# An encoder block on eight cores: the order of the first token tiles, and the end of the last output tile

**Profiler page.** How to read it: one execution, slowest core, us unless ns; L and a number is a source line. 1 busy time by engine, 2 the same in 40 slices (tenths; PEclk the granted TensorE clock), 3 DMA queues, 4 the chain that set the end, 5 groups by cost and what they waited for, 6 DMA issues and landing times.

```text
span 1550.0 us, 34955 instructions; the slowest of 8 cores (1539.2 to 1550.0 us)
## 1 busy us (share of the span) xinstructions
PE 1497.8 (97%) x13457; PEld 960.2 (62%) x13696; DVE 547.9 (35%) x1179; ACT 806.5 (52%) x1167; POOL 122.3 (8%) x188
## 2 busy tenths in 40 slices
PE   5899999999999999999999999999999999999997
PEld 3445444666676776777767777677776776444443
DVE  4576435413322243223322242123421333233333
ACT  4553453455666566666666666656666567111111
POOL 1111122000000000000000100000000011000000
PEclk9999999999999999999999999999999999999999
DMA  9778988012011211201201421120120138344332
GB/s 213 211 197 191 257 205 203 20 22 47 10 22 24 54 22 22 49 10 41 48 9 22 78 54 22 22 49 11 41 49 9 22 61 163 132 156 163 149 150 109
DMA packets 30437, 129.39 MB, mean 83 GB/s; under 512 B 3762, under 2 KB 6210, under 8 KB 21570
## 3 DMA queue, kind: packets, MB, share of 16 engines
q0 software_dynamic: 12096, 44.05, 17.0%
q1 hardware_dynamic: 18180, 83.09, 15.6%
HBM read 154.39 MB, written 16.78 MB: 110 GB/s over the span
## 4 chain that ended last, share of the span: by engine, by line
PE 92%; DMA 3%; DVE 2%; issue 2%; ACT 0%; POOL 0%; DVEq 0%; SPq 0%; POOLq 0%; ACTq 0%
PE PS L559 27%; PE PS L592 15%; PE PS L534 15%; PE PS L744 14%; PE PS L579 14%; PE PS L505 5%; DMA MIX<-wkv 2%; DMA MIX<-x_own 2%; DVE MIX L952 1%; PE PS L471 1%; PE PS L528 0%; PE PS L521 0%; PE PS L566 0%; DVE MIX L968 0%; ACT PG L889 0%
## 5 line engine op out<-in xcount | busy, mean ns | idle before, releaser
L889 ACT ACTIVATE PG<-PS,SMALL 128x1024 bf16<-128x1024 f32 x512 | 570.1, 1114 | 374.7 <-PE PS L579 374.1
L559 PE MATMUL PS<-HN,WR 128*128 128x512 bf16 x1751 | 438.9, 379 | 2.5
L592 PE MATMUL PS<-V,PG 128*128 128x129 bf16 x4096 | 316.7, 220 | 1.9 <-ACT PG L889 1.8
L592 PEld LDWEIGHTS PS<-V,PG 128*128 128x128 bf16 x4096 | 267.1, 98 | 80.2 <-issue 3.8
L559 PEld LDWEIGHTS PS<-HN,WR 128*128 128x128 bf16 x1792 | 171.4, 98 | 191.9
L534 PEld LDWEIGHTS PS<-WQA,HN 128*128 128x128 bf16 x4096 | 245.9, 98 | 44.6
L534 PE MATMUL PS<-WQA,HN 128*128 128x128 bf16 x4096 | 264.6, 219 | 0.0
L744 PE MATMUL PS<-HN,MIX 128*128 128x512 bf16 x754 | 175.0, 379 | 0.7
L579 PE MATMUL PS<-OGQ,KT 128*128 128x512 bf16 x435 | 135.7, 379 | 4.0
L579 PE MATMUL PS<-QT,KT 128*128 128x512 bf16 x433 | 135.1, 379 | 4.2
L744 PEld LDWEIGHTS PS<-HN,MIX 128*128 128x128 bf16 x768 | 75.1, 98 | 90.6
(11 more groups left out here) (136 smaller groups left out, 1189.5 us busy)
## 6 DMA issues: line engine op xcount, KB each, us to landing
WR<-wcv POOLq DMA_DIRECT2D x28, 512.0 KB, 5.2
MIX<-x_oth SPq DMA_DIRECT2D x11, 1024.0 KB, 10.4
MIX<-x_own SPq DMA_DIRECT2D x10, 1024.0 KB, 8.7
WQA<-x_own SPq DMA_DIRECT2D x10, 1024.0 KB, 6.8
TAB<-tabq SPq DMA_DIRECT2D x32, 256.0 KB, 3.1
PG<-x_own SPq DMA_DIRECT2D x6, 1024.0 KB, 4.8
HN<-wout POOLq DMA_DIRECT2D x12, 512.0 KB, 11.7
WR<-x_own SPq DMA_DIRECT2D x6, 1024.0 KB, 4.8
```

The lines of the kernel that those rows point to most:

```text
L559: ins = pe.matmul(out=PS[:, conv_bank(n), :], lhsT=WC[w_home(wi)][:, kc, :], rhs=HN[:, b, kc, :], start=(kc == 0), stop=(kc == KC - 1))
L592: ins = pe.matmul(out=PS[:, 4 + qt // 2, (qt % 2) * 256:(qt % 2) * 256 + 129], lhsT=PT[e % 3][:, i, qt * 128:(qt + 1) * 128], rhs=V1[:, h ...
L889: act.activation(out=PT[e % 3], in_=PS[:, 2 * (e % 2):2 * (e % 2) + 2, :], func=AF.Exp, bias=NEGB, scale=1.0).then_inc(a_ex, 1)
```

**Timings so far.**

| What | us |
|---|---|
| median of 3 runs (lowest, highest) | 1548.23 (1547.62, 1742.54) |
| profiled execution, its own time | 1551.53 |
| its span, slowest core (core 0) | 1550.0 |
| spans of the other cores | 1539.2 to 1545.8 |
| TensorE busy, core 0 | 1497.8 (97%) |
| VectorE, ScalarE busy, core 0 | 547.9, 806.5 |

**Reference program.**

```python
def rmsnorm(x, g):
    xf = x.astype(jnp.float32)
    y = xf * lax.rsqrt(jnp.mean(xf * xf, axis=-1, keepdims=True) + EPS)
    return (y * g.astype(jnp.float32)).astype(x.dtype)

# x (4, 4096, 2048) f32; 8 query heads, 2 kv heads, head_dim 128, conv width 1024
hn = rmsnorm(h, norm_in[layer])
proj = jnp.einsum('bsd,de->bse', hn, w_in[layer])          # (B,S,6656)
q, k, v, g_attn, cb, cc, cx, g_conv = jnp.split(proj, split_idx, axis=-1)
attn = gqa_attention(q, k, v, q_norm[layer], k_norm[layer], tables) * jax.nn.silu(g_attn)
conv = short_conv(cb, cc, cx, conv_w[layer], conv_b[layer]) * jax.nn.silu(g_conv)
mixed = jnp.concatenate([attn, conv], axis=-1)             # (B,S,2048)
h = h + jnp.einsum('bse,ed->bsd', mixed, w_out[layer])
return rmsnorm(h, norm_final)
```

**Change tried.** Fronts: the halo front moves from number 4 to number 6, so own tiles 4 and 5 come ahead of it. VectorE, not ScalarE, copies the gain rows; it scales front f+1 before it copies front f into HN for the first fronts. The WKV quarters are started one by one as x tiles land, and convolution weights are started earlier. TensorE takes three transposes first, then quarter after quarter for the four tiles, then a convolution group between the next tiles. The gains on the second WKV start by quarters. In the last attention block the filling work is spread to later steps.

End: the last 512 columns of the last output tile become two groups of 256; the final gain is multiplied in before the norm is known; VectorE scales two quarters and ScalarE two, with stores from both queues.

```diff
-HALO = 4
+HALO = 6
-S1_COUNT = {4: 1, 5: 1, 17: 2, 18: 2, 19: 2}
+S1_COUNT = {3: 1, 4: 1, 17: 2, 18: 2, 19: 2}
+LAST = [(0, 512), (512, 1024), (1024, 1536), (1536, 1792), (1792, 2048)]
-        return 0 if s == 0 else min(n, 3 + s)
+        return min(n, s + 1) if s else 0
...
+                if f == 4:
+                    sp.wait_ge(d_wkv[1], 16)
                 if f == 5:
-                    sp.wait_ge(d_wkv[1], 16)
-                if f == 6:
-                    sp.wait_ge(d_wkv[3], 16)
+                    sp.wait_ge(d_wkv[2], 16)
+                if f == 7:
+                    wait_x(sp, 5)
...
             front_transposes(0)
             front_transposes(1)
+            front_transposes(2)
             kv_project(1, (0,))
-            front_transposes(2)
             kv_project(2, (0,))
-            kv_project(1, (1,))
-            kv_project(2, (1,))
-            kv_project(3, (0, 1))
             front_transposes(3)
+            kv_project(3, (0,))
             for i in range(1, 4):
+                kv_project(i, (1,))
+            kv_project(4, (0, 1))
+            for i in range(1, 5):
                 kv_project(i, (2,))
-            kv_project(4, (0, 1, 2))
-            front_transposes(4)
             for i in range(1, 5):
                 kv_project(i, (3,))
-            for f in range(4, NFR):
+            front_transposes(4)
+            conv_project(0, range(KC))
+            kv_project(5)
+            front_transposes(5)
+            conv_project(1, range(KC))
...
+            for b in range(4):
+                dve.wait_ge(s_gb, b + 1)
+                ch(dve.tensor_copy(out=GB[:, b * 512:(b + 1) * 512], in_=PS[:, b, :]))
+            ch_wait()
             front_ms(0)
             front_scale(0)
-            front_copy(0)
-            front_ms(1)
-            front_scale(1)
+            for f in range(1, 4):
+                front_ms(f)
+                front_scale(f)
+                front_copy(f - 1)
...
+            wait_x(pool, 0)
+            load_wkv(0)
             front_pow(0)
             wait_x(pool, 1)
-            for c in range(4):
-                pool.dma_start(out=WKV[:, 4 * c:4 * c + 4, :].rearrange("p k c -> p (k c)"),
-                               in_=wkv_d[c]).then_inc(d_wkv[c], 16)
+            load_wkv(1)
             front_pow(1)
+            wait_x(pool, 2)
+            load_wkv(2)
+            load_wkv(3)
+            front_pow(2)
+            front_pow(3)
+            load_conv(0)
...
+            act.wait_ge(p_opow, NOT)
+            act.wait_ge(v_xg, 5)
+            for i in range(2):
+                c = slice(1024 + i * 512, 1536 + i * 512)
+                act.activation(out=xo[:, c], in_=xo[:, c], func=AF.Copy, scale=RL[:, 7:8]).then_inc(a_yo, 1)
+                act.wait_ge(a_yo, i + 1)
+                act.dma_start(out=y[t * 128:(t + 1) * 128, c], in_=xo[:, c]).then_inc(d_y[t % 3], 16)
...
-            for db in range(4):
+            for db in (0, 1):
                 c = slice(db * 512, (db + 1) * 512)
-                dve.scalar_tensor_tensor(out=xo[:, c], in0=xo[:, c], scalar=RL[:, 7:8], in1=GFIN[:, c],
-                                         op0=ALU.mult, op1=ALU.mult).then_inc(v_yo, 1)
+                dve.tensor_scalar(out=xo[:, c], in0=xo[:, c], scalar1=RL[:, 7:8], scalar2=None,
+                                  op0=ALU.mult).then_inc(v_yo, 1)
```

More of the change, by code:

```diff
@@ L46 @@
 NCONV = len(CONV)
-S1_COUNT = {4: 1, 5: 1, 17: 2, 18: 2, 19: 2}
+S1_COUNT = {3: 1, 4: 1, 17: 2, 18: 2, 19: 2}
 S1_COUNT.update({f: 1 for f in list(range(8, 17)) + list(range(20, NFR))})
 S1_FIRST = {f: sum(S1_COUNT.get(i, 0) for i in range(f)) for f in range(-1, NFR)}
-S1_HALO = {5: 0, 23: 1}
+S1_HALO = {7: 0, 23: 1}
 XT_AT = {8: (0,), 9: (1,), 10: (2,), 11: (3,), 12: (4,), 13: (5,), 15: (6,), 16: (8, 9), 17: (7,)}
@@ L108, in conv_bank @@
     return seg_bank(k, 1 if i == 0 else i + 2)
-FIRST_HALVES = 7
+FIRST_HALVES = 6
 HALO_IN = {}
@@ L297, in build_program @@
         s_kv = sem("pe_kv")
+        s_kq = sem("pe_kv_quarter")
         s_kt = sem("pe_k_tr")
@@ L322, in build_program @@
         s_gb = sem("pe_gain_rows")
-        a_gb = sem("act_gain_rows")
         a_warm = sem("act_table")
@@ L346, in build_program @@
         v_yo = sem("dve_yo")
+        v_xg = sem("dve_out_gain")
+        a_yo = sem("act_yo")
         v_ch = sem("dve_chain")
@@ L416, in _ @@
             sp.dma_start(out=IDF, in_=ident_d).then_inc(d_id, 16)
-            for f in range(5):
+            for f in range(4):
                 load_x(f)
+            load_x(HALO)
             for dst, src in ((GQ[:, :], gq_d), (GK, gk_d), (CONVW, convw_d), (CONVB, convb_d)):
                 sp.dma_start(out=dst, in_=src).then_inc(d_const, 16)
+            load_tabk(0)
             sp.dma_start(out=GCOL, in_=gcol_d).then_inc(d_gcol, 16)
-            for f in range(5, NFR):
+            for f in range(4, NFR):
+                if f == HALO:
+                    continue
                 if f == NOT + 1:
@@ L429, in _ @@
                 load_x(f)
-                if f == 6:
-                    load_tabk(0)
                 if f == 7:
@@ L506, in kv_project @@
                                     start=(kc == 0), stop=(kc == KC - 1))
+                    if t == NOT - 1 and kc in (3, 7, 11):
+                        ins.then_inc(s_kq, 1)
                 if 3 in quarters:
@@ L654, in _ @@
             front_transposes(1)
+            front_transposes(2)
             kv_project(1, (0,))
-            front_transposes(2)
             kv_project(2, (0,))
-            kv_project(1, (1,))
-            kv_project(2, (1,))
-            kv_project(3, (0, 1))
             front_transposes(3)
+            kv_project(3, (0,))
             for i in range(1, 4):
+                kv_project(i, (1,))
+            kv_project(4, (0, 1))
+            for i in range(1, 5):
                 kv_project(i, (2,))
-            kv_project(4, (0, 1, 2))
-            front_transposes(4)
             for i in range(1, 5):
                 kv_project(i, (3,))
-            for f in range(4, NFR):
+            front_transposes(4)
[3 more added lines that the diff above has]
+            conv_project(1, range(KC))
+            pe.wait_ge(v_ht, 6)
+            k_transposes(0, 5)
+            kv_project(6)
+            pe.wait_ge(a_kt, 1)
+            front_transposes(6)
+            front_transposes(7)
+            kv_project(7)
+            for f in range(7, NFR):
                 if f < NOT:
@@ L671, in _ @@
                         pe.wait_ge(v_halo, S1_HALO[f - 1] + 1)
-                    if f >= 6 and f % 2 == 0:
+                    if f % 2 == 0:
                         pe.wait_ge(a_kt, (f - 6) // 2 + 1)
                     front_transposes(f + 1)
-                if f > 4 and f != NOT + 1:
+                if f > 7 and f != NOT + 1:
                     kv_project(f)
-                if f >= 5 and f % 2 == 1:
+                if f % 2 == 1:
                     pe.wait_ge(v_ht, min(f + 2, NOT + 1))
@@ L717, in _ @@
             for k in range(NBLK):
+                first = 0 if k else 8
                 for s in range(NST):
@@ L726, in _ @@
                         scores(e + 1)
-                    for hq in range(max(fill_upto(k, s), 0 if k else FIRST_HALVES), fill_upto(k, s + 1)):
+                    for hq in range(max(fill_upto(k, s), first if e else FIRST_HALVES),
+                                    max(fill_upto(k, s + 1), first)):
                         fill(k, *divmod(hq, 8))
@@ L739, in _ @@
                 pe.wait_ge(v_ma, NBLK - NQB + t // 4 + 1)
-                for db in range(4):
+                for db in range(4 if t < NOT - 1 else 3):
                     for ec in range(KC):
@@ L746, in _ @@
                                         start=(ec == 0), stop=(ec == KC - 1))
-                    if t == NOT - 1 and db < 3:
+                    if t == NOT - 1:
                         ins.then_inc(s_op, 1)
@@ L752, in _ @@
                         o_transposes(NBLK - 1, 7)
+                if t < NOT - 1:
+                    ins.then_inc(s_op, 1)
+            t = NOT - 1
+            pe.wait_ge(v_oa, t)
+            for i in (3, 4):
+                for ec in range(KC):
+                    ins = pe.matmul(out=PS[:, (4 * (t % 2) + i) % 8, 0:256], lhsT=MIX[:, ec, t * 128:(t + 1) * 128],
+                                    rhs=WOUT[ec][:, LAST[i][0]:LAST[i][1]], start=(ec == 0), stop=(ec == KC - 1))
                 ins.then_inc(s_op, 1)
@@ L848, in _ @@
             front_square(0)
[L849 to L853, removed]
-            front_copy(0)
-            for f in range(NFR):
+            for f in range(3):
+                front_square(f + 1)
+                front_copy(f)
+            for f in range(2, NFR):
                 if f - 1 in S1_HALO:
@@ L859, in _ @@
                     conv_evict(n)
+                if f == 5:
+                    kt_copy(0, 5)
                 if f < NOT:
                     front_copy(f + 1)
```

(100 more changed lines are left out.)

**Estimate beforehand.** TensorE was taken to set the time nearly everywhere, with DMA limiting the start. Some 9 us less 3 at the start, plus 1.5 to 2 at the end, took about 7.5 from 1548.2: 1541 us, range 1535 to 1547.

**After the run.** Run time went up by 1.0%.

| Kernel | us (median) | ratio to the kernel before, 95% interval |
|---|---|---|
| before | 1548.51 | |
| changed | 1564.55 | 1.0101 [1.0078, 1.0124] |

The changed kernel is 16 us slower. In its profiled execution all eight cores end between 1557.9 and 1561.9 us; before they ended between 1539.2 and 1550.0 us; the mean of the eight grows by 16.9 us.

What follows compares the result with a forecast made beforehand.

Steps and rivals of the forecast that it cites:

- 1 us for the clock: Start of the kernel: about 1 us gained because TensorE's granted clock, 0.83 in the third 20 us stretch, no longer falls.
- moves the halo out of the way and gives TensorE a convolution group to work on while tiles 4 and 5 arrive: Start, front 6's transposes: reordering was to save about 4 us of TensorE's 5.45 us wait for a late x tile.
- The first sentence: Whole kernel: TensorE sets the time nearly everywhere, so only its idle time at the two ends is in reach.
- The way to the other side: Start: earlier weight transfers share full DMA queues, delaying fronts 0 to 3, then tile 5; time would end near 1551 us.
- The discount of 3 us: Start: about 3 us taken off the 9 us gain, because TensorE running ahead meets the same needed transfers again.
- The gain copies off ScalarE: Start of the kernel: about 1 us gained because the gain copies leave ScalarE.
- Scaling ahead: Front 1's transposes: about 3 us saved of a 4.38 us wait for a scaling that stands behind a copy.
- The end: Last output tile: half-sized last groups and four scalings split between two engines together save 1.5 to 2 us.

**Why the prediction was wrong.**

A gain of 7.5 us was forecast, to 1541 us in a range of 1535 to 1547 us; the kernel became 16 us slower, 1564.55 us.

**The main cause.** The halo front moved from number 4 to number 6, and ScalarE's and VectorE's queues were reordered with it; fronts 6 to 9 then reach TensorE late, when it has no other work left. TensorE's waits up to 110 us grew from 22.1 to 33.9 us in the mean of the eight cores, 11.7 of the 16.9 us by which their spans grew. With the new start of the first four tiles and TensorE's new order, but the halo left as front 4 and the other queues as they were from there on, the kernel took 1551.1 us, 3.4 us above before; the rest of the loss, some 12 us, comes only with the halo as front 6 and the queues that go with it. The change also starts loads in another order, but from 44 to 110 us no computing engine of the changed kernel waits for a transfer, save once, for 0.5 us on one core.

The halo has two rows, but it takes a whole turn in the chain of fronts: its scaling on VectorE takes 2.34 us, a full tile's 2.35 us, and TensorE gets 0.53 us of transposes from it and no projection. Before, that turn came while TensorE still had quarters of four projections to run. As front 6 it comes when TensorE has nothing in store: the early quarters and both convolution groups are done by 60.5 us. Front 7's square, statistic, scaling and transposes each stand behind other work, and TensorE waits 0.48, 7.06, 1.57, 1.05 and 3.74 us between 64 and 89 us. The 7.06 us end with the copy of the halo's two rows, 0.16 us of work on VectorE that stood behind a scaling and the rotary work on K. The Trainium skill, page "TensorE: Matmul & The Clock Gate", section "Architectural detail: the array is 16× 32×32, not 1× 128×128", says that ScalarE and VectorE run strictly first in, first out; the trace agrees, with front 7's statistic at 63.94 us although its square ended at about 60 us.

**The clock made it dearer.** Behind the waits the granted clock fell to 0.68 and 0.81 of full speed over 60 to 100 us, that is to 1.2 GHz in parts of it, and a projection took 6.08 us, not 3.62. With matmuls without use in the waits the clock stayed at 1.00 and 6.7 of the 16 us came back (1558.9 us). The clock's share in the difference is smaller, by estimate 4 to 5 us, what the longer waits leave of it, because the kernel before loses clock too (0.83 from 40 to 60 us on core 0). The Trainium skill, page "TensorE: Matmul & The Clock Gate", section "What's actually happening", says that "activity releases the throttle"; the clock of 1.00 with the waits filled agrees with it. The prediction counted 1 us for the clock, as a gain.

**The step that failed** is "moves the halo out of the way and gives TensorE a convolution group to work on while tiles 4 and 5 arrive", put at 4 us of gain plus 1 us of clock. It stopped at the wait it meant to shorten. It did not ask what stands behind the pulled-ahead groups when they are used up, nor whose queue the halo now blocks: five waits of 13.9 us in all, and the clock behind them. It also read the wait of 5.45 us from core 0, the slowest; on four of the eight cores that wait was at most 1.4 us. Up to 64 us the step held in part: the changed kernel was nearly 6 us ahead of core 0, but 2.6 us in the mean of the cores, with 2.0 us of work that the kernel before had already done. By front 10 it was 15 us behind core 0, and 17.5 us in the mean.

**The first sentence** said that TensorE sets the time nearly everywhere. Its busy share of 97% is an average over the whole kernel. From 60 to 100 us it is the order of VectorE and ScalarE that sets the pace: in the changed kernel VectorE is busy only 9.6 us in each of these two stretches of 20, and still it is the one that TensorE mostly waits for.

**The way to the other side** that was named, earlier weight transfers delaying the x tiles, came true at one place and is not the loss. Tile 4's x was issued at 25.66 us, just ahead of the convolution weights that now start earlier (25.83 us, before 33.14 us), and landed only at 40.68 us; before, on core 0, its square began at 36.64 us. TensorE waited 4.09 us there. The discount of 3 us for meeting the transfers again was for just this. But the changed kernel was not behind yet at 64 us, and in the stretch of the loss the DMA share was 0.56 to 0.60. With nothing changed but the first part of the start (gain rows on VectorE, fronts 1 to 3 scaled ahead, the WKV quarters started one by one) the kernel took 1548.7 us, no loss, and with the x load of front 7 issued 12 us sooner the time did not fall (1565.9 us).

**The small terms.** The gain copies off ScalarE: front 0's transposes start 0.9 us earlier in the mean of the eight cores, for a forecast of 1. Scaling ahead: the wait went from 4.38 to 2.21 us, 2.2 us for a forecast of 3, but the next front's wait grew from 1.10 to 3.17 us. The first part of the start alone gained 1 us, at the edge of the noise, with a wait of 4.2 us for convolution weights behind it. The end was put at 1.5 to 2 us. It is 0.5 us in the trace, and nothing that can be measured with the end alone (1548.87 us against 1549.67 us). The term that was missed is the last store: it is issued 4.2 us before the end of the span in the old form (1545.79 to 1550.0 us) and 5.0 us in the new one (1556.92 to 1561.9 us).

**What stays open.** Which part of the halo's turn weighs most, its place in ScalarE's or VectorE's queue or in the two buffers for scaled fronts, wasn't separated. Putting V's and K's evictions ahead on ScalarE, and the halo's copy ahead of K's rotary work on VectorE, won 4.8 us, although the same edit made tile 4 wait 1.6 us longer; other waits that were removed came back in part further on. The halo as front 6 with TensorE's old order wasn't tried, nor were the earlier convolution weights alone; the slowest core of the changed kernel shows no wait on them.

**What to carry to other kernels.**

Work that fills one wait is taken from a later one: before pulling it ahead, list what the engine will have left at each following step, and which in-order queue must deliver the next operand. A small tile is not small for every engine; put it where the engine that waits for it has most in store. Judge a reordering by the lead at several later milestones, not at the wait that it was made for.

**What the runs showed of the hardware that was not expected.**

- Operations on 2 partitions took as long as on 128: 2.34 us against 2.35 us for the scaling of 2048 columns on VectorE, and 1.91 us both for the square on ScalarE.
- Adding 68 matmuls of no use made the changed kernel 5.6 us faster (1558.93 us against 1564.55 us; 6.7 us against its own runs of before), because the granted clock stayed at 1.00.
